# Rotary embedding in a two-layer decoder trunk: the rotated half by a permutation matmul instead of a second projection

### What does this kernel compute?

```python
def apply_rope(x, cos, sin):
    x1, x2 = jnp.split(x.astype(jnp.float32), 2, axis=-1)
    c = cos[None, :, None, :]
    s = sin[None, :, None, :]
    return jnp.concatenate([x1 * c - x2 * s, x2 * c + x1 * s], axis=-1).astype(x.dtype)

def dilated_attention_mixer(q, k, v, cos, sin):
    B, S, _ = q.shape
    q = apply_rope(q.reshape(B, S, ATT_HEADS, HEAD_DIM), cos, sin)
    k = apply_rope(k.reshape(B, S, ATT_HEADS, HEAD_DIM), cos, sin)
    v = v.reshape(B, S, ATT_HEADS, HEAD_DIM)
    outs, lses = zip(*[dilated_window_attn(q, k, v, w, d) for (w, d) in DILATED_PATTERNS])
    ...

for l in range(DEPTH):
    h = rms_norm(x, g_mix_pre[l])
    a_val, a_gate, b_x, b_gate, q, k, v = jnp.split(h @ w_in[l], IN_SPLITS, axis=-1)
    ...
    y_c = dilated_attention_mixer(q, k, v, cos, sin)
    ...
```

### What does the change do?

The half-swapped projection (8 matmuls per token block and tensor) is no longer computed. ScalarE copies the projection from PSUM to a bf16 tile in SBUF, and one matmul with a constant 128x128 permutation matrix gives the half-swapped values in a second PSUM bank; the VectorE operations stay. The work is emitted with a skew of one: a group's projection and copy come before the permutation and VectorE operations of the group before it. The two weight loads of the permuted columns go away.

```diff
...
+    perm_d = din("perm", [128, 128])
...
+        PERMT = a_bf(alloc(128 * 2), 128)
...
+        P.dma("pool", PERMT, perm_d, [], ["PERMT"], "setup2")
...
@@ -421,25 +424,46 @@
             pt_i = 0
             for p in range(4):
                 wq = load_w(w_in[l], 1024 + 512 * p)
-                wqs = load_w(w_in[l], 1024 + 512 * p + 128)
                 wkk = load_w(w_in[l], 1024 + 512 * p + 256)
-                wks = load_w(w_in[l], 1024 + 512 * p + 384)
                 P.dma("pool", WV[:, :, :], w_in[l][24 + p],
                       [], ["WV"], "wv")
-                for tb in range(NTB):
-                    cb = csn_i % 2
-                    csn_i += 1
-                    P.dma("sp", CSN[:, cb, 0, :], cos_d[:, tbs(tb)], [], ["CSN%d" % cb], "csn%d" % cb)
-                    P.dma("sp", CSN[:, cb, 1, :], sin_d[:, tbs(tb)], [], ["CSN%d" % cb], "csn%d" % cb)
-                    for qi_, (w1_, w2_, dst, dk) in enumerate(((wq, wqs, QT, QTK), (wkk, wks, KT, KTK))):
+                csb = {}
+
+                def rope_group(tb, qi_):
+                    w1_, dst, dk = ((wq, QT, QTK), (wkk, KT, KTK))[qi_]
+                    info = {}
+
+                    def a():
+                        if qi_ == 0:
+                            cb = st["csn"] % 2
+                            st["csn"] += 1
+                            csb[tb] = cb
+                            P.dma("sp", CSN[:, cb, 0, :], cos_d[:, tbs(tb)], [], ["CSN%d" % cb], "csn%d" % cb)
+                            P.dma("sp", CSN[:, cb, 1, :], sin_d[:, tbs(tb)], [], ["CSN%d" % cb], "csn%d" % cb)
                         ps, pk = psum()
                         proj(ps[:, :], pk, w1_[0], w1_[1], 0, 128, Hrhs(tb))
+                        P.copy("act", PT[:, qi_, :], ps[:, :], [pk], ["PT%d" % qi_])
+                        info["ps"] = (ps, pk)
+
+                    def b():
+                        ps, pk = info["ps"]
+                        cb = csb[tb]
                         ps2, pk2 = psum()
-                        proj(ps2[:, :], pk2, w2_[0], w2_[1], 0, 128, Hrhs(tb))
+                        P.mm(ps2[:, :], PERMT, PT[:, qi_, :], True, True, ["PERMT", "PT%d" % qi_], [pk2])
                         ra, rb = 2 * qi_, 2 * qi_ + 1
                         P.tt("dve", RT[:, ra, :], ps[:, :], CSN[:, cb, 0, :], ALU.mult, [pk, "CSN%d" % cb], ["RT%d" % ra])
                         P.tt("dve", RT[:, rb, :], ps2[:, :], CSN[:, cb, 1, :], ALU.mult, [pk2, "CSN%d" % cb], ["RT%d" % rb])
                         P.tt("dve", dst[:, tbs(tb)], RT[:, ra, :], RT[:, rb, :], ALU.add, ["RT%d" % ra, "RT%d" % rb], [dk[tb]])
+                    return a, b
+
+                rgs = [rope_group(tb, qi_) for tb in range(NTB) for qi_ in range(2)]
+                pend_r = None
+                for (a_fn, b_fn) in rgs:
+                    a_fn()
+                    if pend_r is not None:
+                        pend_r()
+                    pend_r = b_fn
+                pend_r()
...
-                preissue(w_in[l + 1], [1024, 1152, 1280])
+                preissue(w_in[l + 1], [1024, 1280])
...
+def _perm_matrix():
+    pm = np.zeros((128, 128), np.float32)
+    for m in range(128):
+        pm[64 * (m // 64) + ((m % 64) + 32) % 64, m] = 1.0
+    return pm
...
```

More of the change, by code:

```diff
@@ L275, in build @@
         DUMMY = CST[:, 2:3]
-        st = {"ps": 0, "sq": 0, "rs": 0, "ws": 0, "pt": 0}
+        st = {"ps": 0, "sq": 0, "rs": 0, "ws": 0, "pt": 0, "csn": 0}
         def psum():
@@ L1045, in _prep_shared @@
         "ident": np.eye(128, dtype=np.float32),
+        "perm": _perm_matrix(),
     }
```

### What does the profiler show before the change?

The page is one execution under the profiler, slowest core; times in us unless marked ns, Lnnn a source line. Parts: engine busy times, 40 slices in busy tenths (PEclk is TensorE's granted clock), DMA queues, the critical chain, the costliest instruction groups (busy, mean ns, idle before and its releaser), DMA issues.

```text
span 3298.4 us, 38240 instructions; the slowest of 8 cores (3285.2 to 3298.4 us)
## 1 busy us (share of the span) xinstructions
PE 2532.4 (77%) x11385; PEld 1103.3 (33%) x11568; DVE 1635.8 (50%) x2510; ACT 1618.6 (49%) x2935; POOL 220.0 (7%) x407
## 2 busy tenths in 40 slices
PE   4878877547498798898778778794557969988984
PEld 1333333212243243343323333331213424433431
DVE  4445543235223895397155545513360268917942
ACT  2533352445254685386243533425452558826841
POOL 1000000000101010010010000000001001100100
PEclk9677658778699798999876577597768979999997
DMA  5122101012413253343321022000214114433433
GB/s 153 17 55 55 38 12 26 10 22 33 67 23 51 44 76 56 59 74 62 54 50 40 16 55 49 17 10 13 32 30 74 30 29 73 77 63 51 72 63 119
DMA packets 71174, 160.64 MB, mean 49 GB/s; under 512 B 9152, under 2 KB 11456, under 8 KB 67904
## 3 DMA queue, kind: packets, MB, share of 16 engines
q0 software_dynamic: 55584, 113.83, 22.0%
q1 hardware_dynamic: 15392, 44.37, 4.9%
HBM read 255.19 MB, written 8.39 MB: 80 GB/s over the span
## 4 chain that ended last, share of the span: by engine, by line
PE 54%; DVE 18%; ACT 10%; issue 9%; DMA 6%; DVEq 0%; SPq 0%; ACTq 0%; POOLq 0%; POOL 0%
PE ps L90 54%; DVE arena L107 10%; ACT arena L98 7%; DVE arena L101 7%; ACT arena L111 2%; DMA arena<-arena 1%; DMA arena<-memT 1%; DMA arena<-cos 1%; DMA arena<-w_mkv 1%; ACT L98 1%; DMA arena<-sin 1%; DMA arena<-xT 1%; DVE arena L113 1%; DVE arena L119 1%; DVEq L166 0%
## 5 line engine op out<-in xcount | busy, mean ns | idle before, releaser
L90 PE MATMUL ps<-arena 128*128 128x512 bf16 (+4 forms) x11385 | 2532.4, 376 | 723.5 <-ACT arena L98 252.7
L90 PEld LDWEIGHTS ps<-arena 128*128 128x128 bf16 (+1 forms) x11568 | 1103.3, 104 | 2152.0 <-issue 1199.2
L107 DVE SCALAR_TENSOR_TENSOR arena<-arena 128x512 f32<-128x512 f32 (+3 forms) x1116 | 819.0, 761 | 704.1 <-ACT arena L98 665.5
L101 DVE TENSOR_TENSOR arena<-arena 128x512 bf16<-128x512 f32 (+6 forms) x796 | 502.3, 633 | 376.4 <-ACT arena L98 261.6
L111 ACT COPY arena<-ps 128x512 f32<-128x512 f32 x624 | 362.0, 581 | 523.9 <-PE ps L90 496.8
L98 ACT ACTIVATE arena<-arena 128x512 bf16<-128x512 f32 (+4 forms) x746 | 481.7, 695 | 163.6 <-DVE arena L107 80.1
L98 ACT ACTIVATE arena<-ps,arena 128x512 f32<-128x512 f32 (+1 forms) x458 | 344.4, 760 | 137.5 <-PE ps L90 109.0
L101 DVE TENSOR_TENSOR arena<-ps,arena 128x512 f32<-128x512 f32 (+1 forms) x336 | 270.3, 826 | 255.0 <-PE ps L90 228.8
L98 ACT ACTIVATE arena<-ps 128x512 bf16<-128x512 f32 (+1 forms) x448 | 250.2, 578 | 242.1 <-PE ps L90 199.2
L111 ACT COPY arena<-arena 128x2 f32<-128x2 f32 (+1 forms) x368 | 117.4, 320 | 247.4 <-DVE arena L101 246.7
L111 ACT CAST arena<-ps 128x256 bf16<-128x256 f32 (+1 forms) x224 | 100.0, 467 | 175.5 <-PE ps L90 144.2
(11 more groups left out here) (12 smaller groups left out, 63.8 us busy)
## 6 DMA issues: line engine op xcount, KB each, us to landing
arena<-w_up POOLq DMA_DIRECT2D x176, 256.0 KB, 3.7
arena<-w_dn POOLq DMA_DIRECT2D x32, 704.0 KB, 6.3
arena<-w_in POOLq DMA_DIRECT2D x56, 256.0 KB, 4.9
arena<-xT SPq DMA_DIRECT2D x8, 1024.0 KB, 17.1
arena<-cos SPq DMA_DIRECT2D x32, 256.0 KB, 3.6
arena<-sin SPq DMA_DIRECT2D x32, 256.0 KB, 3.2
arena<-arena SPq DMA_DIRECT2D x16, 512.0 KB, 4.2
arena<-w_out POOLq DMA_DIRECT2D x32, 256.0 KB, 3.7
```

Of the source, the lines that this page charges most:

```text
L90: self.add("pe", lambda e: e.matmul(out, lhsT, rhs, start=start, stop=stop), r, w)
L101: self.add(eng, lambda e: e.tensor_tensor(out=out, in0=in0, in1=in1, op=op), r, w)
L107: self.add(eng, lambda e: e.scalar_tensor_tensor(out=out, in0=in0, scalar=scalar, in1=in1, op0=op0, op1=op1), r, w)
```

### How long did it take before?

| | |
|---|---|
| time before, two runs | 3304.02 and 3557.43 us |
| profiled execution | 3300.64 us, span of its slowest core 3298.4 us |
| TensorE busy | 2532.4 us, 77% of the span, 11385 matmuls |
| VectorE busy | 1635.8 us, 50% |
| ScalarE busy | 1618.6 us, 49% |
| chain that ended last | PE 54%, DVE 18%, ACT 10%, issue 9%, DMA 6% |
| issue to landing, cosine and sine loads (median) | 3.6 and 3.2 us |
| granted TensorE clock, 157 to 207 us (a rotation) | 0.91 |
| granted TensorE clock, 207 to 266 us (the attention behind it) | 0.50 |

### Did it help?

The edit saved 0.63% of the run time.

The changed kernel takes 0.9937 of the time before (95% interval 0.9919 to 0.9955): 3288.84 us, median of 11 runs, where the kernel before had 3311.07 us in the same comparison. Both medians hold a few disturbed runs and the ratio does not, so the gain is read from the ratio: 0.63% of the about 3303 us of an undisturbed run of before, 21 us.

What follows compares the result with a forecast made beforehand. VectorE and the last sine load, mostly not TensorE, were taken to end the rotations. Four stages gaining about 4 us and four 1 to 2 make 22 us: 3304 - 22 = 3282 us; alternatives 3205 us (TensorE-bound) and 3390 us (low clock).

Steps and rivals of the forecast that it cites:

- the removed matmuls are mostly off the path: Rotations: 56 matmuls saved a stage are 12.4 us, about 99 us in all, only if TensorE set the end; mostly not.
- what is left is VectorE and the cosine and sine loads: Rotations: VectorE needs 16 us for eight groups; the last block also waits for its sine, landing 3.2 us after issue.
- the first stages: First attention stages: said to have the same shape as the stage examined, which gains about 4.9 us; given 4 us.
- the last sine load of the kernel before was priced at 3.2 us: Last block of the examined rotation: sine issued at 189.8 us, so a start near 193 us instead of 197.9 us.
- The fourth stages: Among four stages given 1 to 2 us; one rotation already lasts only 18.2 us and gains 1 us or less.
- a granted clock that stays at 0.50 in the rotations: Strongest way to a longer time: matmuls of about 0.44 us, eight stages lose 85 us, 3390 us; lead hides most.

### Why the prediction came out right, and where its reasons did not

The forecast was 3282 us, 22 us less, from shorter rotations at the head of the eight attention stages. Measured was a ratio of 0.9937 (0.9919 to 0.9955), 21 us, and the rotations (from VectorE's first pair of products to ScalarE's K copies) account for it: 173.3 us in sum before, 152.0 us after, each read on the slowest core of one profiled execution.

**Right: the removed matmuls are mostly off the path.** By matmul time alone the change was worth about 99 us; the prediction said that VectorE and not TensorE ends most rotations. With the permutation matmul issued eight times, so that TensorE had all its work back, six of the eight rotations kept their length of 18 to 20 us; only the first stage of each layer went back from 18.3 to 23.0 us. In the others TensorE runs ahead during ScalarE's Ln and Exp, two DMAs and VectorE's multiplications at the end of the previous stage, 17.2 to 20.4 us in the two kernels.

**Right: what is left is VectorE and the cosine and sine loads.** When the sine no longer had to wait for the cosine to land, the changed kernel fell to 0.9867 of the time before, and every rotation to 16.1 to 16.5 us, eight groups at 2.0 us of VectorE.

**Wrong: the first stages do not have the same shape as the second.** The prediction gave them 4 us because VectorE would end them too. In the kernel before VectorE waits there for TensorE from group to group, 3.45 us apart. They gained 4.6 and 4.7 us, and lost that again when the matmuls were put back. That the 4 us came so close is luck.

**Wrong: the last sine load of the kernel before was priced at 3.2 us, which left a 5.78 us wait of VectorE to TensorE.** The prediction took 3.2 us, the median of all sine loads, and had the last block of the second stage start near 193 us in place of 197.9 us; what held it until 197.9 us could then only be TensorE, as the trace's row names it. But TensorE was done with that block's matmuls by 193.4 us already before the change. The block waited for its sine, which took 7.9 us to land, beside four weight loads of the next stage that went out at 188 to 193 us, each as TensorE finished with a tile. The changed kernel loads two tiles fewer per stage, so its four buffers hold the q and k tiles of two stages. The next loads stand in the queue behind v's tile, which waits for v's projection, and go out after the rotation in most stages; the sine then landed in 3.2 us. So the size was right by luck, and the cause of it another one. That the weight loads are the cause was shown on the kernel before itself: with both projections kept and only those loads held back until the K copies, it took 0.9955 of its time (0.994 to 0.997), and the six later rotations fell from 127.3 to 108.0 us.

The main cause of the measured 21 us is therefore twofold: 9.4 us from the two first rotations, where fewer matmuls freed a TensorE-bound stretch (23.0 to 18.3 us each), and 11.9 us from the six later ones, where weight loads mostly no longer run beside the last sine. Fewer matmuls alone do not bring the second part: with the second projection simply left out and the loads free to go when they like, the time was 0.9979 (0.996 to 0.9999), as three loads came out just ahead of the sine or beside it; with the loads held back as well it was 0.9943 (0.9922 to 0.9965).

The Trainium skill, "DMA: Bandwidth & Descriptors", section "Queues, rings and completion order", says that each DMA engine takes turns, packet by packet, between the queues that have work for it. The traces fit that, as the sine on the SyncE queue took 5.0 to 8.7 us in most stages in which three or four weight loads on the GpSimd queue met it, and 2.8 to 3.7 us in most others; the turns themselves no run here shows.

**Smaller misses.** The fourth stages were to gain 1 to 2 us and lost 0.4 and 1.0 us. In them one weight load of the changed kernel still goes out inside the rotation (at 396.5 and 2004.9 us), and the last sine took 4.4 and 3.4 us; whether that is the whole loss was not tested. The way to a longer time, a granted clock that stays at 0.50 in the rotations, did not come: the stretches from Ln to the K copies had 0.80 to 0.87 after, 0.90 to 0.96 before, and the attention behind them kept its 70 us.

### What carries over to other kernels?

Before counting removed work as gain, find what the last consumer of the stretch waits for, block by block, and check a wait's named releaser against that engine's own end: here the last release of a weight buffer showed TensorE done with q and k 4.5 us before the end of the wait that was put down to it. A load that is issued when an engine finishes may collide with a small load that the critical path needs; when such a load can start is part of the cost of any change to that engine. Two loads into halves of one buffer should not share a dependency key: taking that false order away brought the changed kernel from 0.9937 to 0.9867 of the time before, about as much again as the whole change.

### What did the runs show of the hardware?

A 256 KB sine load that met no weight load of its core landed in 3.0 us in the median (2.8 to 5.4 us; 600 of the 768 loads for the last two blocks of the rotations, counted on all eight cores of the six profiled kernels in which the sine waits for the cosine). With three or four 256 KB weight loads of another queue in flight during it, it took 5.6 us (3.5 to 8.7 us, 83 loads).

Less TensorE work lowered TensorE's granted clock (0.82 to 0.81 over the kernel, 0.96 to 0.80 from 160 to 200 us before and 155 to 192 us after) and with the matmuls put back it was 0.82 again. The lower clock cost no time that a rotation shows: it came with a TensorE that waited.
